# Turning the gated FFN product in 32x32 blocks on VectorE instead of whole on TensorE

**Profiler page.** The page is one execution under the profiler, slowest core; times in us unless marked ns, Lnnn a source line. Parts: engine busy times, 40 slices in busy tenths (PEclk is TensorE's granted clock), DMA queues, the critical chain, the costliest instruction groups (busy, mean ns, idle before and its releaser), DMA issues.

```text
span 2160.9 us, 26759 instructions
## 1 busy us (share of the span) xinstructions
PE 2124.4 (98%) x11122; PEld 1792.1 (83%) x11122; DVE 1271.2 (59%) x1454; ACT 1019.5 (47%) x1164; POOL 106.8 (5%) x236
## 2 busy tenths in 40 slices
PE   7999999999999999999999999999999999999998
PEld 7978877888978888988888889878888888887887
DVE  5765466455565456755465456885556455787543
ACT  4454445444454434454453444754445434566342
POOL 0010010000010000000010000010001000001000
PEclk9999999999999999999999999999999999999999
DMA  8476555656445556565556555246556656435552
GB/s 266 160 239 215 177 175 186 212 192 194 141 154 197 179 172 196 189 200 190 181 201 222 184 184 178 99 159 197 189 175 214 218 185 194 143 112 172 188 183 90
DMA packets 291608, 394.42 MB, mean 183 GB/s; under 512 B 10388, under 2 KB 257476, under 8 KB 291360
## 3 DMA queue, kind: packets, MB, share of 16 engines
q1 hardware_dynamic: 283744, 368.22, 51.9%
q10 hardware_dynamic: 4032, 14.68, 2.1%
q0 software_dynamic: 3712, 9.81, 1.7%
HBM read 391.60 MB, written 2.12 MB: 182 GB/s over the span
## 4 chain that ended last, share of the span: by engine, by line
PE 91%; DVE 4%; ACT 2%; DMA 1%; issue 1%; POOL 1%; SPq 0%; POOLq 0%; DVEq 0%; ACTq 0%
PE psum L519 26%; PE psum L521 26%; PE psum L520 26%; PE psum L600 2%; PE psum L546 2%; PE psum L549 2%; PE psum L553 2%; PE psum L629 1%; DVE w_lo L1438 1%; DMA raw<-in_ffn_w_down 1%; ACT squares L1122 1%; PE psum L986 0%; DMA raw<-in_conv_w_in 0%; PE psum L1014 0%; PE psum L813 0%
## 5 line engine op out<-in xcount | busy, mean ns | idle before, releaser
L1438 DVE TENSOR_TENSOR w_lo<-raw,w_hi 128x2048 fp32r<-128x2048 f32 x349 | 798.1, 2291 | 465.8 <-ACT w_hi L1096 465.6
L1096 ACT ACTIVATE w_hi<-raw 128x2048 fp32r<-128x2048 f32 x349 | 665.6, 1911 | 260.5 <-PE psum L521 191.3
L519 PE MATMUL psum<-w_hi,xT 128*128 128x512 f32 (+1 forms) x1568 | 595.7, 380 | 6.5 <-DVE xT L1775 2.7
L521 PE MATMUL psum<-w_hi,xT 128*128 128x512 f32 (+1 forms) x1568 | 584.8, 373 | 0.0
L520 PE MATMUL psum<-w_lo,xT 128*128 128x512 f32 (+1 forms) x1568 | 584.8, 373 | 0.0
L519 PEld LDWEIGHTS psum<-w_hi,xT 128*128 128x128 f32 x1568 | 295.1, 188 | 62.8 <-issue 4.2
L521 PEld LDWEIGHTS psum<-w_hi,xT 128*128 128x128 f32 x1568 | 295.3, 188 | 53.8
L520 PEld LDWEIGHTS psum<-w_lo,xT 128*128 128x128 f32 x1568 | 295.6, 189 | 50.0
L519 PE MATMUL psum<-w_hi,h_hi 128*128 128x512 f32 x768 | 303.5, 395 | 0.0
L521 PE MATMUL psum<-w_hi,h_lo 128*128 128x512 f32 x768 | 301.4, 392 | 0.0
L520 PE MATMUL psum<-w_lo,h_hi 128*128 128x512 f32 x768 | 301.3, 392 | 0.0
(11 more groups left out here) (227 smaller groups left out, 1655.6 us busy)
## 6 DMA issues: line engine op xcount, KB each, us to landing
raw<-in_ffn_w_in SPq DMA_DIRECT2D x176, 512.0 KB, 4.8
raw<-in_ffn_w_gate SPq DMA_DIRECT2D x88, 512.0 KB, 3.7
raw<-in_ffn_w_up SPq DMA_DIRECT2D x88, 512.0 KB, 4.7
raw<-in_ffn_w_down SPq DMA_DIRECT2D x44, 1024.0 KB, 4.9
raw<-in_ffn_w_out SPq DMA_DIRECT2D x44, 1024.0 KB, 4.9
raw<-in_mix_w_in SPq DMA_DIRECT2D x28, 1024.0 KB, 5.3
raw<-in_conv_w_in SPq DMA_DIRECT2D x24, 1024.0 KB, 5.3
raw<-in_attn_w_qkv SPq DMA_DIRECT2D x12, 1024.0 KB, 5.3
```

What stands on the lines that cost most here:

```text
L519: pe.matmul(dst, l_hi, r_hi, start=first, stop=False, skip_group_check=loose)
L521: return pe.matmul(dst, l_lo, r_hi, start=False, stop=last, skip_group_check=loose)
L1096: return act.activation(dst, source, ACT.Copy, **kw)
L1438: dve.tensor_tensor(w_lo[u % LO_RING][:], raw[u % LO_RING][:], f32(w_hi[hi_slot[u]][:]), ALU.subtract).then_inc(lo_ready, 1)
```

**Timings so far.**

| what | before |
|---|---|
| median of 3 runs | 2164.5 us |
| the profiled execution's own time | 2162.98 us |
| its span in the profile | 2160.9 us |
| TensorE (PE) busy | 2124.4 us, 98% |
| VectorE (DVE) busy | 1271.2 us, 59% |
| ScalarE (ACT) busy | 1019.5 us, 47% |
| chain that ended last, by engine | PE 91%, DVE 4%, ACT 2% |
| chain, line of the transposes (L600) | 2% |
| HBM over the span | 182 GB/s |
| mean granted TensorE clock | 0.999 |

**Computes.**

```python
def _swiglu(xn, w_gate, w_up, w_down):
    return (jax.nn.silu(xn @ w_gate) * (xn @ w_up)) @ w_down

# first four layers, one FFN each
    f = _swiglu(_rms(x, g[2]), ffn_w_gate[i], ffn_w_up[i], ffn_w_down[i])
    x = x + _rms(f, g[3])
# last two layers, two FFNs each
    h = swiglu(rms_norm(x, g[0]), ffn_w_in[layer, 0], ffn_w_out[layer, 0])
    x = x + 0.5 * rms_norm(h, g[1])
```

**Change tried.** For steps 1 to 8 of each FFN stage's 11 (0, 9 and 10 stay as they were), TensorE's four transposes are gone. VectorE waits for its own two products and then turns them by sixteen transposes into a new SBUF buffer, `h_turned`: for each pair of 32-partition groups one instruction moves four 32x32 blocks. After that it waits for the last of them, and goes on with the weight unit and `h_lo` as before. ScalarE's copy to `h_hi` and VectorE's `h_lo` read `h_turned` in place of the PSUM bank. The buffer lies in the region that the FFN and conv stages share.

```diff
+TURNED_BY_VECTOR = range(1, 9)
...
+            sb("below_h_turned", [P, 3856], scope=g)
+            h_turned = sb("h_turned", [P, 2, S], scope=g)
...
                 def columns(i):
 
+                    if i in TURNED_BY_VECTOR:
+                        seen.skip(prod_ready, 2)
+                        return
                     pe.wait_ge(prod_ready, seen.next(prod_ready, 2))
                     product_columns(4 + 2 * (i % 2))
...
-                    act.wait_ge(prodT_done, seen.next(prodT_done))
-                    copy(h_hi[i % H_BUFFERS][:], pair(4 + 2 * (i % 2))).then_inc(hh_ready, 1)
+                    if i in TURNED_BY_VECTOR:
+                        act.wait_ge(hT_ready, seen.next(hT_ready))
+                        copy(h_hi[i % H_BUFFERS][:], h_turned[:]).then_inc(hh_ready, 1)
+                    else:
+                        act.wait_ge(prodT_done, seen.next(prodT_done))
+                        copy(h_hi[i % H_BUFFERS][:], pair(4 + 2 * (i % 2))).then_inc(hh_ready, 1)
...
+            def turn_product(products):
+
+                dve.wait_ge(prod_ready, products)
+                rows = prod.rearrange("p h (c n) -> p h c n", c=2)
+                cols = h_turned[:].rearrange("p c (h n) -> p h c n", h=H)
+                for i in range(4):
+                    for j in range(4):
+                        ins = dve.transpose(cols[32 * j:32 * j + 32, :, :, 32 * i:32 * i + 32],
+                                            rows[32 * i:32 * i + 32, :, :, 32 * j:32 * j + 32])
+                ins.then_inc(hT_ready, 1)
+                dve.wait_ge(hT_ready, seen.next(hT_ready))
...
+                    if i in TURNED_BY_VECTOR:
+                        turn_product(b_prod + 2 * (i + 1))
                     advance(min(second + 6 - early, end + 2))
-                    low_of_h(i, pair(4 + 2 * (i % 2)))
+                    low_of_h(i, h_turned[:] if i in TURNED_BY_VECTOR else pair(4 + 2 * (i % 2)))
```

More of the change, by code:

```diff
@@ L377, in build @@
         prodT_done = sem("prodT_done")
+        hT_ready = sem("hT_ready")
         u_ready = sem("u_ready")
@@ L1484, in ffn @@
                 end = u + COUNT["ffn"]
+                b_prod = 2 * FFN_STEPS * len([s for s in stages[:st["n"]] if s["kind"] == "ffn"])
+                b_prod += len([s for s in stages[:st["n"]] if s["kind"] == "conv"])
                 for i in range(FFN_STEPS):
```

**Predicted.** It took TensorE to bound the FFN stages, with VectorE's sixteen added transposes per step off the path. Removing TensorE's four saves 64 x 0.44 = 28.2 us; from 2164.5 us, with a little lost at stage ends, 2137 us, range 2131 to 2151.

**After the run.** The kernel now needs 1.5% less time.

The changed kernel takes 2131.25 us (median of 4 runs, 2130.95 to 2132.74) against 2163.93 us (4 runs): 32.7 us less, a ratio of 0.9849 with a 95% interval of 0.9838 to 0.9861. The two profiled spans differ by 30.1 us (2160.9 to 2130.8).

What follows compares the result with a forecast made beforehand.

Steps and rivals of the forecast that it cites:

- main line: FFN stages: TensorE sets the pace, so removing its transposes shortens them if VectorE stays ahead; faster by over 0.2%, chance 0.88.
- the four transposes at 0.44 us a step: TensorE's chain in eight steps of each of eight FFN stages: removing them saves 64 x 0.44 = 28.2 us.
- a little lost at the stage ends: FFN stage ends: a small loss against the saving, leaving 28 us below 2164.5 us.
- the price of one VectorE transpose: VectorE, 128 elements: about 0.29 us, by a straight line from two-operand passes; sixteen per step would be 4.6 us.
- 13.1 of 16.3: VectorE's busy time in us per changed FFN step with sixteen transposes added, against the step's length.
- helps a little: Chain from product to low part: no longer waits for TensorE's turn, a small gain without a figure.
- The prediction's own sum of times: Turning, ScalarE's copy, VectorE's weight split and low part: low part ends near 779.7, against 778.25 before.
- 8 us by the prediction: Low part in an FFN step: ready near 779.7, read by TensorE near 787.8, so 8 us to spare.
- The way to the other side: One VectorE transpose costs 0.6 us or more: VectorE bounds at 18.1 us a step, near 2248 us; slower, chance 0.08.

**Why the prediction was right in its main line, and where it was off.**

**The main cause.** TensorE set the pace of the FFN stages, and the change takes four transposes out of its stream in 64 steps. With those transposes put back beside VectorE's the kernel took 2161.93 us, ratio 0.9995 to the kernel before (2162.63 us); with no turning at all in the 64 steps it took 2132.92 us, against 2131.25 us with VectorE turning. So the time follows TensorE's four transposes, and nothing else in the change shows: the stretches from the second silu of step 0 to that of step 10, added up over all eight stages, come to 1246.5 us before and 1245.8 us with the transposes put back, to 1215.2 us with VectorE turning and 1215.1 us without any turning.

**The size of the gain.** The prediction priced the four transposes at 0.44 us a step, from the chain of waits: 28.2 us over 64 steps, and 2137 us in all. That term was too small. In the traces the eight stages became 31.3 us shorter. Of the 3.1 us more, 1.5 us are the step's price, which is 0.46 us. The other 1.6 us are a wait that the prediction put at nothing: in the first stage TensorE had once been idle for 1.60 us before its transposes, until the product was there. The 0.7 us kept back for "a little lost at the stage ends" did not come. The medians differ by 32.7 us (interval of the ratio 0.9838 to 0.9861, that is 30.1 to 35.1 us), or by 31.4 us against the 2162.63 us of the kernel before in another set of 13 runs. That the median, 2131.25 us, still fell into the predicted range, 0.25 us above its lower end of 2131 us, is luck: the mechanism was right, the size was short.

**The price on VectorE.** The prediction drew the price of one VectorE transpose by a straight line from two other operations, 0.29 us for 128 elements; it was 0.303 us. Sixteen were to be 4.6 us; they took 5.05 us from the first one's start to the last one's end, and VectorE's busy time rose by 4.67 us a step (299.1 us over 64). In one step, from silu to silu (743.63 to 760.01), VectorE was busy for 13.11 of 16.38 us, where the prediction had 13.1 of 16.3. A line through two operations of another kind need not have come so near: that part is luck.

**A step that failed.** The prediction held that the chain from product to low part "helps a little", as it no longer waits for TensorE's turn. It grew, from 7.2 to 9.0 us after the silu, because sixteen transposes and one weight unit stand in it on VectorE. The prediction's own sum of times had it longer too, with the low part at 779.7 in place of 778.25, and contradicted that sentence. This cost nothing, since TensorE asks for the low part 7.1 us later still (8 us by the prediction). Nor is there a gain in being free of TensorE's turn: the kernel with both kinds of transposes has that freedom and took the time of before.

**The way to the other side.** The prediction named VectorE as the bound if one transpose cost 0.6 us, with 18.1 us a step and 2248 us. With the transposes done twice, which is that price (2 x 0.303 us), the step was 18.26 us and the kernel took 2235.62 us. The mechanism is shown; the time was 12 us lower than said, because VectorE did not set all eight steps of a stage. In the sixth stage the seven steps in which TensorE waited for it were 9.4 us longer than before, 1.3 us each as said. The steps ahead of them (0 and 1), where VectorE was still early enough, were together only 0.5 us longer, and the step after them was 1.1 us shorter: 8.7 us in place of the 10.4 us of eight such steps.

**The rule for choosing an engine.** The Trainium skill, "VectorE: DVE Perf Modes", section "Rules for kernel authors", says for a 128x128 transpose: "Use TensorE if PSUM dest is OK; xbar DMA otherwise". Here PSUM was a good destination and TensorE needs 0.46 us a step against VectorE's 5.05 us, and yet the kernel is 1.5% faster with VectorE: the measurement decides, and what counted here was which engine had time to spare.

**What to carry to other kernels.**

Where one engine is busy from end to end, work can be worth moving off it even to an engine that needs eleven times as long (5.05 against 0.46 us), as long as that engine's work per step stays under the step: here 13.1 of 16.4 us. Work out both numbers first: the time that the bound engine's stream closes up by, and the other engine's busy time per step with the added work; where the second passes the step the sign turns: with the VectorE transposes done twice a step took 18.26 us, and the kernel was 3.4% slower than before. The length of a side chain matters only against the moment when its result is wanted, and that is read from the timeline. And add up the changed piece over all stages before taking the difference of two spans for the gain: here 31.3 us in the stages stood behind a span difference of 30.1 us, as the changed kernel's profiled execution had lost 1.4 us ahead of its first FFN stage.

**What had not been expected.**

The four TensorE transposes take 0.60 us in the timeline, from the first one's start to the last one's end, and 0.44 us in the chain; taking them out closed the stream by 0.46 us. Here the chain was the better price of the two, as TensorE's stream was full.

The same stretch of the sixth FFN stage came out alike to about a tenth of a microsecond wherever TensorE had the same work: 155.52 us in the kernel before and 155.42 us with both kinds of transposes, 151.82 us with VectorE's alone and 151.70 us with none, whether VectorE was busy for 82 or 120 us of them. In this case a VectorE that is busy half again as long does not slow TensorE's stream measurably.
